# Ten of sixteen k-tiles of the FFN input products by seven block products, with combinations seeded in PSUM

**Trace summary.** One profiled execution on the slowest core, in us unless ns is written; L12 is line 12 of the kernel. 1 busy time (PEld: TensorE's weight loads), 2 busy tenths in 40 slices (PEclk: granted clock), 3 DMA queues, 4 the chain that ended last, 5 costly groups with the idle time before them and its releaser, 6 DMA issues.

```text
span 1801.7 us, 22755 instructions
## 1 busy us (share of the span) xinstructions
PE 1796.4 (100%) x8227; PEld 1491.4 (83%) x8227; DVE 1509.1 (84%) x1594; ACT 1071.0 (59%) x1295; POOL 60.7 (3%) x93
## 2 busy tenths in 40 slices
PE   9999999999999999999999999999999999999999
PEld 7888888888888888888888888888888888888887
DVE  7899999999899887667766666798999999998986
ACT  7566656666665554556656555566666666666553
POOL 0000000000000000111010000000000000000000
PEclk9999999999999999999999999999999999999999
DMA  9777776665546566655555445777777777454654
GB/s 359 235 238 233 234 230 210 221 222 186 164 169 251 188 220 212 197 171 164 164 164 187 143 166 182 257 222 224 235 238 240 227 232 237 127 187 164 238 206 141
DMA packets 181286, 372.92 MB, mean 207 GB/s; under 512 B 7504, under 2 KB 8544, under 8 KB 178400
## 3 DMA queue, kind: packets, MB, share of 16 engines
q1 hardware_dynamic: 178304, 351.02, 55.7%
q0 software_dynamic: 2880, 20.97, 6.6%
q10 hardware_dynamic: 32, 0.01, 0.0%
HBM read 348.91 MB, written 2.10 MB: 195 GB/s over the span
## 4 chain that ended last, share of the span: by engine, by line
PE 100%; DVE 0%; ACT 0%; POOL 0%; issue 0%; ACTq 0%; POOLq 0%
PE acc L539 14%; PE acc L541 14%; PE acc L540 13%; PE acc L601 8%; PE acc L599 8%; PE acc L600 8%; PE turn L612 4%; PE turn L613 4%; PE turn L614 4%; PE acc L612 3%; PE acc L614 3%; PE acc L613 3%; PE turn L570 1%; PE turn L716 1%; PE turn L715 1%; PE turn L714 1%
## 5 line engine op out<-in xcount | busy, mean ns | idle before, releaser
L1327 DVE TENSOR_TENSOR w_lo<-w_raw,w_hi 128x1024 fp32r<-128x1024 f32 x167 | 205.1, 1238 | 132.6 <-ACT w_hi L944 132.1
L944 ACT ACTIVATE w_hi<-w_raw 128x1024 fp32r<-128x1024 f32 x166 | 175.4, 1059 | 198.7 <-PE acc L541 177.1
L963 ACT ACTIVATE w_hi<-b 128x1024 fp32r<-128x1024 f32 x200 | 212.5, 1063 | 117.9 <-PE acc L601 76.1
L1338 DVE TENSOR_TENSOR w_lo<-b,w_hi 128x1024 fp32r<-128x1024 f32 x200 | 240.7, 1221 | 35.3 <-ACT w_hi L963 29.8
L977 ACT ACTIVATE w_hi<-w_raw 128x1024 fp32r<-128x1024 f32 x176 | 185.2, 1058 | 121.1 <-PE acc L541 87.8
L601 PE MATMUL acc<-w_hi,h_lo 128*128 128x512 f32 x640 | 249.1, 389 | 0.0
L599 PE MATMUL acc<-w_hi,h_hi 128*128 128x512 f32 x640 | 249.0, 389 | 0.0
L600 PE MATMUL acc<-w_lo,h_hi 128*128 128x512 f32 x640 | 249.0, 389 | 0.0
L1348 DVE TENSOR_TENSOR w_lo<-w_raw,w_hi 128x1024 fp32r<-128x1024 f32 x176 | 213.0, 1222 | 32.1 <-ACT w_hi L977 28.7
L963 ACT ACTIVATE w_hi<-w_raw 128x1024 fp32r<-128x1024 f32 x160 | 169.5, 1061 | 91.6 <-PE acc L601 64.1
L1338 DVE TENSOR_TENSOR w_lo<-w_raw,w_hi 128x1024 fp32r<-128x1024 f32 x160 | 191.9, 1220 | 28.8 <-ACT w_hi L963 26.2
(11 more groups left out here) (220 smaller groups left out, 3250.5 us busy)
## 6 DMA issues: line engine op xcount, KB each, us to landing
w_raw<-in_ffn_w_in SPq DMA_DIRECT2D x94, 1024.0 KB, 5.1
w_raw<-in_ffn_w_out SPq DMA_DIRECT2D x88, 1024.0 KB, 5.2
b<-in_ffn_w_in SPq DMA_DIRECT2D x80, 1024.0 KB, 5.3
w_raw<-in_w_in SPq DMA_DIRECT2D x48, 1024.0 KB, 5.0
b<-t POOLq DMA_DIRECT2D x20, 1024.0 KB, 8.3
w_raw<-in_w_out SPq DMA_DIRECT2D x16, 1024.0 KB, 4.9
w_raw<-in_ffn_w_in SPq DMA_DIRECT2D x4, 512.0 KB, 7.1
x_sb<-in_x SPq DMA_DIRECT2D x3, 512.0 KB, 9.5
```

What stands on the lines that cost most here:

```text
L944: nc.scalar.activation(w_hi[:, u % RING, 0:count, :], w_raw[:, slot, k0:k0 + count, :], ACT.Copy).then_inc(hi_ready, 1)
L963: nc.scalar.activation(w_hi[:, slot, :, :], in_raw(piece)[:, k0:k0 + UK, :], ACT.Copy).then_inc(hi_ready, 1)
L1327: nc.vector.tensor_tensor(w_lo[:, slot, 0:count, :], w_raw[:, v // 2 % RAW, k0:k0 + count, :], w_hi[:, slot, 0:count, :].bitcast(F32), ALU ...
L1338: nc.vector.tensor_tensor(w_lo[:, slot, :, :], in_raw(piece)[:, k0:k0 + UK, :], w_hi[:, slot, :, :].bitcast(F32), ALU.subtract).then_inc(l ...
```

**Starting point.**

| | before |
|---|---|
| median of three runs | 1803.63 us |
| profiled execution, its own time | 1803.53 us |
| its span in the trace | 1801.7 us |
| TensorE matmul (PE) busy | 1796.4 us, 8227 instructions |
| TensorE weight load (PEld) busy | 1491.4 us |
| VectorE (DVE) busy | 1509.1 us, 1594 instructions |
| ScalarE (ACT) busy | 1071.0 us, 1295 instructions |
| granted TensorE clock, mean | 1.00 |
| DMA | 372.92 MB, mean 207 GB/s |

**Reference program.**

```python
def swiglu_ffn(x, g, w_in, w_out):
    h = rms_norm(x, g)
    gate, up = jnp.split(h @ w_in, 2, axis=-1)
    return (jax.nn.silu(gate) * up) @ w_out

x = x + 0.5 * swiglu_ffn(x, ffn1_norm, ffn1_w_in, ffn1_w_out)
# ... attention mix ...
x = x + 0.5 * swiglu_ffn(x, ffn2_norm, ffn2_w_in, ffn2_w_out)
```

**Modification.** In the input stages `KS` goes from four to five: ten of the 16 k-tiles go through block products of five k-tiles each (units of two, two and one), and six stay plain. P1 and P6 accumulate in one PSUM bank. ScalarE copies P1 into the gate's bank as the start of the sum there, and later the third combination; VectorE writes the other two combinations into the up bank. Further matmuls accumulate on them. Silu reads the gate from PSUM, and the gating reads the up half from PSUM. The three plain up units of an iteration are computed between the products of the next iteration (after P1 and P5), or in `hidden_last` after the last one. Two of VectorE's weight sums are cut in two. The loops over iterations are unrolled. Buffers and loads follow. The diff, cut to its core:

```diff
@@ -53,20 +53,41 @@
-KS = 4
+KS = 5
...
-IN_RAW = ((G0, 0), (G0, 2), (G1, 0), (G1, 2), (B11, 0), (B11, 2), (T1, 0), (T1, 2), (U0, 0), (B21, 0), (B21, 2),
-          (U0, 2), (T1, 0), (T1, 2), (B22, 0), (B22, 2), (B12, 0), (B12, 2), (B21, 0), (B21, 2), (U1, 0), (U1, 2))
-IN_UNITS = len(IN_RAW)
-P1, P5, UP0, P2, UP1, P6, P3, P7, P4, UP2 = 4, 6, 8, 9, 11, 12, 14, 16, 18, 20
-SUM_OF = {P5: 1, P5 + 1: 1, P6: 3, P6 + 1: 3, P7: 2, P7 + 1: 2}
-IN_SUMS = 3
-FREED = {G0: 2, G1: 4, B11: 6, U0: 12, B22: 16, B12: 18, B21: 20, U1: 22}
-assert 2 * IN_UNITS % RING == 0 and K_PLAIN == 2 * KT and IN_LOOPS == 2 * IN_PAIRS and KS == KT
+PIECE_K = {G0: (0, 4), G1: (4, 2), U0: (0, 4), U1: (4, 2)}
+PIECE_SLOT = {G0: 0, G1: 1, U0: 2, U1: 1}
+PRODUCTS = {"P1": B11, "P5": T1, "P2": B21, "P6": T1, "P7": B12, "P3": B22, "P4": B21}
+PLAIN = {"GA": (G0, 0, 2, 0), "GB": (G0, 2, 2, 2), "GC": (G1, 0, 2, 4),
+         "UA": (U1, 0, 2, 4), "UB": (U0, 0, 2, 0), "UC": (U0, 2, 2, 2)}
+IN_SUMS = 5
+
+
+def loop_units(i):
+
+    up = {"P1": ("UA",), "P5": ("UB", "UC")} if i else {}
+    order = []
+    for name in ("P1", "P5", "P2", "P6", "P7", "P3", "GA", "GB", "GC", "P4"):
+        if name in PLAIN:
+            order.append((i, name) + PLAIN[name][:3])
+        else:
+            order += [(i, name, PRODUCTS[name], k0, min(UK, KS - k0)) for k0 in range(0, KS, UK)]
+        order += [(i - 1, plain) + PLAIN[plain][:3] for plain in up.get(name, ())]
+    return order
+
+
+IN_ORDER = [unit for i in range(IN_LOOPS) for unit in loop_units(i)]
+IN_ORDER += [(IN_LOOPS - 1, plain) + PLAIN[plain][:3] for plain in ("UA", "UB", "UC")]
+IN_UNITS = len(IN_ORDER)
+FIRST = {}
+LAST = {}
+for v, (i, name, _, _, _) in enumerate(IN_ORDER):
+    FIRST.setdefault((i, name), v)
+    LAST[i, name] = v
+assert KS == KT + 1 and K_PLAIN == KT + UK
...
@@ -588,40 +636,52 @@
...
-            def form(s_in, u0, half, p, lhs, o, start, stop):
...
+            def form(s_in, i, name, lhs, o, start, stop):
+
+                for v in range(FIRST[i, name], LAST[i, name] + 1):
+                    u = UNIT[s_in] + IN_FIRST + v
+                    pe.wait_ge(lo_ready, u + 1)
+                    slot = u % RING
+                    k0, count = IN_ORDER[v][3:]
+                    for kk in range(count):
+                        hi, lo = lhs(k0 + kk)
+                        last = stop and k0 + kk == KS - 1
+                        nc.tensor.matmul(o, hi, w_hi[:, slot, kk, :], start=start and k0 + kk == 0, stop=False,
+                                         skip_group_check=True)
+                        nc.tensor.matmul(o, hi, w_lo[:, slot, kk, :], start=False, stop=False, skip_group_check=True)
+                        mm = nc.tensor.matmul(o, lo, w_hi[:, slot, kk, :], start=False, stop=last, skip_group_check=True)
                     mm.then_inc(units_used, 1)
...
@@ -680,30 +740,42 @@
...
+            def hidden(s_in, i, r0, n):
+
+                done = IN_LOOPS * n + i
+                up = i > 0
+                if i == 0 and s_in == IN2:
                     pe.wait_ge(bank_free[2], READS[s_in][2])
-                form(s_in, u0, half, P1, block_of(0, 0), partial[0], True, True)
-                form(s_in, u0, half, P5, sum_of(1), partial[1], True, True)
-                in_unit(s_in, u0, half, UP0, 0, 1, False, False)
-                form(s_in, u0, half, P2, block_of(1, 0), banks[0][:, 0, :], False, True)
-                in_unit(s_in, u0, half, UP1, UK, 1, True, False)
-                pe.wait_ge(partial_copied, at(3, 3 * IN_LOOPS * n + 1))
-                form(s_in, u0, half, P6, sum_of(2), partial[0], True, True)
-                form(s_in, u0, half, P3, sum_of(4), banks[1][:, 0, :], False, False)
-                pe.wait_ge(partial_copied, at(3, 3 * IN_LOOPS * n + 2))
-                form(s_in, u0, half, P7, sum_of(3), partial[0], True, True)
-                form(s_in, u0, half, P4, block_of(1, 1), banks[0][:, 1, :], False, True)
-                for v in range(UP2, IN_UNITS):
-                    in_unit(s_in, u0, half, v, UK * (v - UP2 + 2), 1, True, v == IN_UNITS - 1)
+                if done:
+                    pe.wait_ge(u2_copied, done)
+                form(s_in, i, "P1", block_of(0, 0), partial[0], True, False)
+                if up:
+                    pe.wait_ge(c22_seeded, done)
+                    plain_unit(s_in, i - 1, "UA", 1)
+                else:
+                    pe.wait_ge(s_ready, S_GROUPS * n + 1)
+                form(s_in, i, "P5", sum_of(1), partial[1], True, True)
+                if up:
+                    plain_unit(s_in, i - 1, "UB", 1)
+                    plain_unit(s_in, i - 1, "UC", 1, True)
+                pe.wait_ge(p1_seeded, done + 1)
+                form(s_in, i, "P2", block_of(1, 0), banks[0][:, 0, :], False, False)
+                turn_rows(r0 + i, 0, splits(r0), None, r0 + i)
+                form(s_in, i, "P6", sum_of(2), partial[0], False, True)
+                pe.wait_ge(turn_hi, r0 + i + 1)
+                form(s_in, i, "P7", sum_of(3), product[6], True, True)
+                pe.wait_ge(c12_seeded, done + 1)
+                form(s_in, i, "P3", sum_of(4), banks[1][:, 0, :], False, False)
+                pe.wait_ge(u3_seeded, done + 1)
+                for name in ("GA", "GB", "GC"):
+                    plain_unit(s_in, i, name, 0)
+                form(s_in, i, "P4", block_of(1, 1), banks[0][:, 1, :], False, True)
+
+            def hidden_last(s_in, n):
+
+                pe.wait_ge(c22_seeded, IN_LOOPS * (n + 1))
+                for name in ("UA", "UB", "UC"):
+                    plain_unit(s_in, IN_LOOPS - 1, name, 1, name == "UC")
...
             def ffn(s_in, s_out, r0, n, final):
                 hidden_first(s_in, r0)
-                with pe.Fori(0, IN_PAIRS) as i:
-                    for half in range(2):
-                        hidden(s_in, i, half, r0, n)
+                for i in range(IN_LOOPS):
+                    hidden(s_in, i, r0, n)
+                hidden_last(s_in, n)
...
@@ -1001,15 +1079,29 @@
...
+                    act.wait_ge(gated, IN_LOOPS * n + i)
+                else:
+                    act.wait_ge(bank_free[0], READS[s_in][0] + 1)
+                act.wait_ge(units_used, UNIT[s_in] + IN_FIRST + LAST[i, "P1"] + 1)
+                nc.scalar.activation(acc[0][:, 0, :], partial[0], ACT.Copy).then_inc(p1_seeded, 1)
+
+            def copy_u2(s_in, n, i):
+
+                act.wait_ge(units_used, UNIT[s_in] + IN_FIRST + LAST[i, "P6"] + 1)
+                nc.scalar.activation(rows[:, 0, 0, :], partial[0], ACT.Copy).then_inc(u2_copied, 1)
+
+            def seed_u3(n, i):
+
+                act.wait_ge(u3_made, IN_LOOPS * n + i + 1)
+                nc.scalar.activation(acc[0][:, 1, :], rows[:, 0, 1, :], ACT.Copy).then_inc(u3_seeded, 1)
+
+            def copy_act(i, r0):
+
+                act.wait_ge(rows_turned, r0 + i + 1)
+                nc.scalar.activation(act_raw[:, KT * i:KT * (i + 1), :], turn4[0], ACT.Copy).then_inc(turn_hi, 1)
 
             def round_act(j):
...
@@ -1040,28 +1133,37 @@
...
+            def hidden(s_in, s_out, i, r0, n):
+
+                ending = i == IN_LOOPS - 1
+                split_in_hi(s_in, n, LAST[i - 1, "P4"] + 5 if i else RING, LAST[i, "P1"] + 5)
+                seed_p1(s_in, n, i)
+                split_in_hi(s_in, n, LAST[i, "P1"] + 5, FIRST[i, "P6"] + 3)
+                copy_act(i, r0)
+                split_in_hi(s_in, n, FIRST[i, "P6"] + 3, LAST[i, "P6"] + 4)
+                copy_u2(s_in, n, i)
+                split_in_hi(s_in, n, LAST[i, "P6"] + 4, LAST[i, "P7"] + 5)
+                seed_u3(n, i)
+                if not ending:
+                    split_in_hi(s_in, n, LAST[i, "P7"] + 5, LAST[i, "P4"] + 5)
+                    silu(s_in, n, i)
+                    return
+                split_in_hi(s_in, n, LAST[i, "P7"] + 5, LAST[i, "UA"] + 1)
+                round_act(0)
+                split_in_hi(s_in, n, FIRST[i, "UB"], LAST[i, "UC"] + 1)
+                split_out_hi(s_out, n, 0, 1)
+                silu(s_in, n, i)
+                round_act(1)
+                split_out_hi(s_out, n, 1, 4)
...
@@ -1420,54 +1518,96 @@
...
+            def first_sum(s_in, n, i):
+
+                done = IN_LOOPS * n + i
+                dve.wait_ge(lo_ready, UNIT[s_in] + IN_FIRST + (LAST[i - 1, "P6"] + 1 if i else 0))
+                dve.wait_ge(block_landed[B11 - B11], 16 * (done + 1))
+                dve.wait_ge(block_landed[B12 - B11], 16 * (done + 1))
+                if done:
+                    dve.wait_ge(full_sum_landed[0], 16 * done)
+                    dve.wait_ge(full_sum_landed[1], 16 * done)
                 weight_sum(t_1[:, :, :], b_12[:, :, :], b_11[:, :, :], ALU.add)
+            def third_sum(n, i, k0, k1):
+
+                dve.wait_ge(block_landed[B22 - B11], 16 * (IN_LOOPS * n + i + 1))
+                dve.wait_ge(sum_ready, SUMS * n + IN_SUMS * i + 1)
```

(166 more changed lines are left out.)

204 lines of the change are left out of this document (77 added, 127 removed).

**Outcome.** Run time went up by 1.2%.

The changed kernel takes 1826.4 us (median of four runs, 1824.05 to 1827.02) against 1804.21 us before (four runs). The ratio is 1.0119, 95% interval 1.0102 to 1.0137: slower by 22 us, where 1797.5 us was forecast.

What follows compares the result with a forecast made beforehand. TensorE was taken to bound the kernel while VectorE delivers its splits in time. 1803.6 - 13.3 (products) + 2 (waits) + 6 (first iterations) = 1798.3, put at 1797.5 us since waits may overlap with slack; range 1791 to 1806 us.

Steps and rivals of the forecast that it cites:

- Three products fewer in each of twenty chunks save 13.3 us: Input stages: 177 products for 180 in an iteration save 0.67 us from 41.70, 13.3 us in twenty iterations.
- VectorE has 38.2 us of work in a chunk of 41.0, so it fits, with 0.1 us of wait a chunk, 2 us in all: Input-stage iterations: VectorE work rises from 37.5 to 38.2 us, leaving 2.8 us of slack; waits add 2 us.
- The first chunk of each stage stalls for 3 us: First iteration of each input stage: without up units between products, TensorE stalls 3 us, 6 in both stages.
- The rest of the kernel stays: Outside the changed iterations: stage ends otherwise much as before, with no term in the sum.
- Unrolling costs nothing visible: Unrolled loops over iterations: expected to cost nothing visible, with no term in the sum.
- tight handoffs stall TensorE in every chunk, 1816 us: Input-stage iterations, slow side: 1 us of stall in each of twenty gives 1816 us; slower by over 0.2% had chance 0.16.
- some tenths early: Walk through an input-stage iteration: P5 and the gate unit after P3 get their splits only some tenths of a microsecond early.

**Why the prediction was wrong.**

The main cause of the slowdown: TensorE now waits for VectorE's weight splits (`w_lo`), at the start of each input stage and in every chunk, that is in every iteration over 512 gate and 512 up columns. The change takes away three products a chunk, but also the slack that the plain units gave. The changed kernel took 1826.4 us. With one thing each on VectorE and ScalarE put later and all tiles on multiples of 512 bytes, it took 1806.61 us; with 5 us of VectorE's sums a chunk left out as well, at the same products and handoffs through PSUM, it took 1793.59 us. A second cause, unconnected with the products, is 7.6 us of layout.

- "Three products fewer in each of twenty chunks save 13.3 us": right. At 226.7 ns each they are 0.68 us, and the chunk that needed 41.69 us takes 41.03 to 41.06 once VectorE is relieved.
- "VectorE has 38.2 us of work in a chunk of 41.0, so it fits, with 0.1 us of wait a chunk, 2 us in all": this is the step that failed. The average was right; in a stretch of 100 us VectorE is 92.7% busy in the changed kernel and was 92.2% before. But its work must end unit by unit. TensorE found its split missing by some tenths of a microsecond at the plain up unit behind P1, at P5, at P7, at P3 and at the first gate unit. A chunk took 41.80 us, 0.79 above the 41.01 due. In 18 later chunks that is 14 us, not 2. That the ring holds only four units, and that the last unit of every product is now half as large but fills a place like any other, can be read in the program; what they add to the waits was not measured.
- One of these waits was not VectorE's load but ScalarE's order: its copy of the turned activation rows stood ahead of the high part of the first split of P7. Moving it back by one unit gave 5.2 us alone.
- "The first chunk of each stage stalls for 3 us": a stall was rightly expected and its size was not. The second stage's waits were 0.74 + 1.51 + 0.71 + 1.04 = 4.0 us. In the first stage they were 6.69 + 0.44 + 1.51 + 0.71 + 1.04 = 10.4 us. Ahead of the longest one, VectorE stood 3.07 us waiting for a small DMA of inputs of the attention's lambda sums, and worked 0.8 us on these, before it began the first weight sum. Before the change it came to them 4.6 us later, at 57.70 for 53.05 us, did not wait, and TensorE had plain units to fill the time. With the lambda sums moved behind the first chunk the kernel took 1821.12 us, 5.3 less. The layout has a part in the same wait: the loads ran at 387 GB/s for 408, and with the layout mended alone the wait was 4.59 us.
- Behind the 6.69 us of idle time, TensorE worked at half its clock, about 1.4 us longer than at the full one. That cost nothing here: the first load of P5 came 5.2 us after the first one of P1 at either clock, as it waited for VectorE.
- "The rest of the kernel stays": wrong, and not looked at. A scratch tile got 64 bytes smaller, and the stationary tiles behind it lost their place on multiples of 512 bytes. The first output stage took 2.2 us more, the second 3.1 and attention 0.5, and with the place given back they took 2.2, 2.6 and 0.5 less. The same 64 bytes in the kernel before, with no instruction changed, took it from 1804.0 to 1811.62 us; the changed kernel with its tiles on multiples of 512 again took 1818.79 for 1826.4.
- "Unrolling costs nothing visible": agrees with what was measured, as the output stages were slowed alike in a kernel that keeps its loops, and a chunk of the unrolled program took 41.03 us once VectorE was relieved.

The sum by the trace: -13.3 us for the products, +14 in the later chunks, +16 in the two first chunks (14.4 of waits, 1.4 of half clock in place of a wait), +6 in the stages whose products were not changed, about +23 us, against 22 measured. The strongest way to the slow side that the prediction named, "tight handoffs stall TensorE in every chunk, 1816 us", had a stall in every chunk and nearly its size, 1 us for 0.8. It did not say whose work stalls it, and it is 10 us short, since it kept 6 us for the first chunks and nothing for the layout. Its chance was put at 0.16, on the strength of a walk through the order that came out at "some tenths early".

What was left open: why 64 bytes matter to the stationary tile and to the loads. The Trainium skill, "SBUF — State Buffer", section "Operand start alignment", asks of a float32 operand no more than a multiple of 4 bytes; that rule is about what is legal, and both layouts here are. Which of the distances from 512 bytes are costly was not tried. Nor was a kernel that relieves VectorE and still computes the right product, so what the change can gain in the end is not shown.

**What to carry to other kernels.**

Before trading products of a saturated engine for work of its supplier, walk the supplier's stream unit by unit, and treat a margin of some tenths of a microsecond as a stall. Ask too where the supplier now comes to each DMA earlier than before: a wait that the old trace does not have can appear. Plain units hide waits of the supplier; look at what they hid before moving them away. In the diff, look for changed sizes of small tiles too: they shift everything allocated behind them, and stages that nobody touched can get slower.

**What was not expected of the hardware.**

Products of 128 x 512 in float32r follow each other at 226.7 ns when the stationary pieces of 512 bytes start on a multiple of 512 bytes. When the pieces started 64 bytes before one, in both output stages at clock 1.00, the mean was 229 ns, and the three products on one piece pair came at 225, 230 and 232 ns. DMAs into tiles that started 64 bytes before a multiple of 512 moved 387 GB/s with all 16 engines busy, for 408 on a multiple.

TensorE was idle for 6.69 us, and its granted clock fell to half while it was. Around the restart the mean was 0.73 and 0.59 of full speed in two stretches of 5 us: eight weight loads took 0.29 to 0.33 us for 0.19, at 1.2 of 2.4 GHz, for about 3 us. This row of the changed kernel, with no product in it, has the clock at 0.50:

```profile
58.00:60.00 2.00, 0.00 (x0) 0.00 (x0) 2.00 (x2) 0.24 (x1) 0.00 (x0) 0.50 0.83 309
```

After a wait of only 2.33 us (with VectorE's lambda sums moved behind the first chunk) the clock fell as well, to 0.53 in a stretch of 2 us, when TensorE was already working again. With first waits of 0.82 and 1.93 us (that order, ScalarE's later copy and the mended layout together) it stayed at 1.00. The Trainium skill, "TensorE: Matmul & The Clock Gate", section "What's actually happening", gives 1.2 GHz as the clock of an idle array; the row above agrees, with 0.50.

When TensorE catches up with its supplier, the next three to twelve products come mostly at 229 to 236 ns, even when no further wait is shown. Yet the wait costs less than the idle time beside it, since the load after it follows at once: in a later chunk of the kernel with all three edits, a load shown with 0.39 us of idle time came 0.58 us after the last and the next one 0.11 us later, and eleven loads on, the stream was 0.28 us behind the pace of 226.7 ns.
